# Order of the score matmuls in the sliding-window attention of a hybrid decoder step

**Trace summary.** One profiled execution on the slowest core, in us unless ns is written; L12 is line 12 of the kernel. 1 busy time (PEld: TensorE's weight loads), 2 busy tenths in 40 slices (PEclk: granted clock), 3 DMA queues, 4 the chain that ended last, 5 costly groups with the idle time before them and its releaser, 6 DMA issues.

```text
span 2043.4 us, 29998 instructions
## 1 busy us (share of the span) xinstructions
PE 1846.2 (90%) x10358; PEld 1515.2 (74%) x10358; DVE 1193.8 (58%) x1710; ACT 830.3 (41%) x1501; POOL 303.4 (15%) x320
## 2 busy tenths in 40 slices
PE   4599999999999999999979899339999999999965
PEld 3488888888888888888865688327777777777742
DVE  4365557555565555655546233557777777777716
ACT  2343334333343333433322122206666666666623
POOL 2211112111121111211110011320000000000024
PEclk8799999999999999999987699659999999999977
DMA  5820006000050003300028623638999999999954
GB/s 208 270 68 27 27 17 185 27 27 27 7 181 28 26 27 100 102 27 27 17 95 297 222 103 106 241 126 305 399 399 398 397 399 399 399 397 399 369 193 177
DMA packets 177466, 370.20 MB, mean 181 GB/s; under 512 B 22080, under 2 KB 67856, under 8 KB 177208
## 3 DMA queue, kind: packets, MB, share of 16 engines
q1 hardware_dynamic: 162864, 320.75, 43.5%
q0 software_dynamic: 9968, 32.35, 4.2%
q10 hardware_dynamic: 4608, 16.78, 2.0%
HBM read 320.49 MB, written 59.67 MB: 186 GB/s over the span
## 4 chain that ended last, share of the span: by engine, by line
PE 79%; issue 9%; DVE 6%; DMA 2%; ACT 2%; POOL 2%; POOLq 0%; SPq 0%; ACTq 0%; DVEq 0%
PE PS L1701 14%; PE PS L1750 14%; PE PS L1703 14%; PE PS L1702 14%; PE PS L1995 5%; PE PS L1708 2%; PE PS L1789 2%; PE PS L1826 2%; PE PS L1825 1%; PE PS L1851 1%; PE PS L1858 1%; PE PS L1808 1%; PE PS L1815 1%; PE PS L1816 1%; PE PS L1817 1%
## 5 line engine op out<-in xcount | busy, mean ns | idle before, releaser
L1568 DVE TENSOR_TENSOR wm_lo<-raw,wm_hi 128x2048 fp32r<-128x2048 f32 x156 | 352.0, 2289 | 147.3 <-ACT wm_hi L1132 147.3
L1750 PE MATMUL PS<-hT,wn 128*128 128x128 f32 x2880 | 333.3, 277 | 0.0
L1132 ACT CAST wm_hi<-raw 128x2048 fp32r<-128x2048 f32 x160 | 301.7, 1908 | 75.3 <-PE PS L1703 75.3
L1750 PEld LDWEIGHTS PS<-hT,wn 128*128 128x128 f32 x2880 | 326.4, 193 | 4.5 <-issue 0.2
L1701 PE MATMUL PS<-w_hi,hT_hl 128*128 128x512 f32 x576 | 234.3, 407 | 7.8 <-DVE hT_hl L1270 5.4
L1703 PE MATMUL PS<-w_hi,hT_hl 128*128 128x512 f32 x576 | 227.8, 395 | 0.0
L1702 PE MATMUL PS<-w_lo,hT_hl 128*128 128x512 f32 x576 | 227.7, 395 | 0.0
L1701 PE MATMUL PS<-wm_hi,xT_hi 128*128 128x512 f32 x512 | 203.8, 398 | 3.1 <-DVE xT_lo L1633 3.1
L1703 PE MATMUL PS<-wm_hi,xT_lo 128*128 128x512 f32 x512 | 201.1, 393 | 0.0
L1702 PE MATMUL PS<-wm_lo,xT_hi 128*128 128x512 f32 x512 | 200.6, 392 | 0.0
L1324 DVE SCALAR_TENSOR_TENSOR Sc<-PS,bias 128x512 f32<-128x512 f32 (+1 forms) x72 | 44.2, 655 | 181.5 <-PE PS L1789 181.5
(11 more groups left out here) (329 smaller groups left out, 3029.4 us busy)
## 6 DMA issues: line engine op xcount, KB each, us to landing
raw<-in_w_gate SPq DMA_DIRECT2D x64, 1024.0 KB, 9.7
raw<-in_w_up SPq DMA_DIRECT2D x64, 1024.0 KB, 10.5
raw<-in_w_down SPq DMA_DIRECT2D x64, 1024.0 KB, 10.8
hT<-hT_dram SPq DMA_DIRECT2D x36, 512.0 KB, 3.2
braw<-in_w_in SPq DMA_DIRECT2D x16, 1024.0 KB, 11.1
obuf_dram<-yb ACTq DMA_DIRECT2D x32, 512.0 KB, 6.8
obuf_dram<-h_dram SPq DMA_DIRECT2D x2, 4608.0 KB, 25.5
h_dram<-hn SPq DMA_DIRECT2D x9, 512.0 KB, 6.2
```

What stands on the lines that cost most here:

```text
L1132: act.copy(wm_hi[:, j], raw[:, j]).then_inc(m_hi[j // 4], 1)
L1568: dve.tensor_tensor(wm_lo[:, j], raw[:, j], BF(wm_hi[:, j]), ALU.subtract).then_inc(m_lo[j // 4], 1)
L1750: last = pe.matmul(out, wn[:, k, c:c + P], hT(k), start=(k == 0), stop=(k == KC - 1))
```

**Timings so far.**

- median of 3: 2048.7 us (2045.19 to 2048.91)
- the profiled execution: 2045.19 us, span 2043.4 us
- mean granted TensorE clock: 0.944 of full
- TensorE busy (matmul): 1846.2 us, 90% of the span
- VectorE busy: 1193.8 us, 58%
- ScalarE busy: 830.3 us, 41%
- GpSimd busy: 303.4 us, 15%
- chain of waits, share of TensorE: 79%
- of it, line of the score matmuls (L1789): 2%

**Task.**

```python
HEAD_DIM = 64; ATT_KV_HEADS = 4; GQA_GROUP = 4; WINDOW = 128; ATT_BLOCK = 128
kk = jnp.concatenate([prev(kb), kb], axis=2)          # previous and own block of keys
vv = jnp.concatenate([prev(vb), vb], axis=2)
scores = jnp.einsum('nbqkgd,nbckd->nbkgqc', qb, kk).astype(jnp.float32) * (HEAD_DIM ** -0.5)
scores = scores + rel_bias_for(dist, rel_bias)
p = sink_softmax(scores, mask[None, :, None, None], sinks)
o = jnp.einsum('nbkgqc,nbckd->nbqkgd', p.astype(v.dtype), vv)
```

**Patch.** The eight score matmuls of a step (four in the first step of a group) are the same, with the same operands and destinations, in another order. Before, the half of the partitions is the innermost loop, so that consecutive matmuls alternate between the halves. After, the half is the outermost loop: four matmuls on partitions 0 to 63, then four on 64 to 127; within a half, two consecutive ones use the same queries, with the previous and then the own block's keys.

```diff
                 pe.wait_ge(b_kd, 16 * (n + 1))
                 pe.wait_ge(b_pc, upto(n - 1))
                 pe.wait_ge(b_pd, upto(n - 1))
-                for c in range(2):
-                    for keys in ((1 - s, s) if not first else (s,)):
-                        for half in range(2):
-                            r = slice(half * HD, (half + 1) * HD)
-                            k0 = c * 2 * P + (P if keys == s else 0)
-                            last = pe.matmul(PS[:, half, k0:k0 + P], qa[r, c, :], ka[keys][r, :], start=True, stop=True)
+                for half in range(2):
+                    r = slice(half * HD, (half + 1) * HD)
+                    for c in range(2):
+                        if not first:
+                            pe.matmul(PS[:, half, c * 2 * P:c * 2 * P + P], qa[r, c, :], ka[1 - s][r, :], start=True, stop=True)
+                        last = pe.matmul(PS[:, half, c * 2 * P + P:(c + 1) * 2 * P], qa[r, c, :], ka[s][r, :], start=True, stop=True)
                 last.then_inc(b_sc, 1)
```

**Estimate beforehand.** TensorE was taken to bound the group loop (stage B), with nothing hiding added time. Full and first steps, 32 x 0.65 + 4 x 0.2 = 21.6 us, on 2048 us gave 2070 us, range 2060 to 2078.

**Outcome.** The edit cost 0.83% of the run time.

| | before | after |
|---|---|---|
| median | 2047.39 us (2045.19 to 2048.91, 4 runs) | 2063.98 us (2062.24 to 2065.47, 4 runs) |
| ratio | | 1.0083, interval 1.007 to 1.0094 |
| span of the profiled execution | 2043.4 us | 2058.3 us |

What follows compares the result with a forecast made beforehand.

Steps and rivals of the forecast that it cites:

- TensorE bounds the stage, and nothing hides the loss: Group loop (stage B, 937 us): TensorE busy 929.91 us, waits 7.1 us; anything added to its queue lengthens the run.
- The 59 ns pace before means two matmuls at once: Score matmuls of a step: 15 gaps share 0.89 us, read as eight inner gaps at 107 ns and seven almost free.
- A full step loses six gaps, 0.65 us: Scores of 32 full steps: one of seven neighbouring pairs still crosses halves, six gaps become about 0.11 us, +0.65 us each.
- A first step loses 0.2 us: Scores of the four first steps: three crossings between halves become one, +0.2 us each.
- The two terms together: Stage B, full and first steps summed: 32 x 0.65 + 4 x 0.2 = 21.6 us.
- The rival, that half-height matmuls go at 59 ns alone: Score matmuls: neighbours never overlapped, time stays 2048 us or falls to 2046 us; within 0.2% 0.10, faster 0.03.

**Why the prediction was right, and where its sum was too large.**

The kernel went from 2047.39 to 2063.98 us because the score matmuls lost half of their overlap on the two halves of TensorE's array. Each uses 64 of 128 rows. With the halves alternating, eight of them take 1.09 us a step; with four on one half and then four on the other they take 1.64 us; 32 full steps make 17.5 us, against about 17 us measured. With full-height work put between the two groups of four, so that nothing can overlap, the four of one half alone took 1.16 us, as long as the eight had, and the kernel took 2090.66 us against 2046.51. That shows the overlap to be the cause.

- **TensorE bounds the stage, and nothing hides the loss.** This was right. TensorE is busy 929.91 of 937 us there before and 948.08 of 955 us after, at granted clock 1.00 (2.4 GHz) both times; its waits on VectorE in that stretch went from 7.1 to 6.9 us. VectorE got the scores later (its waits for them grew from 181.5 to 198.7 us), but all of TensorE's queue behind them moved along.
- **The 59 ns pace before means two matmuls at once.** This was right, though the records do not lie as the prediction had them. It counted eight gaps of 107 ns inside the matmuls and seven almost free ones between neighbours. The records of a step start in eight pairs, 6 ns apart, one of each half, with 0.21 us between the first two pairs and 0.11 us between the others. Both sums give 0.89 us, and that is luck: the first gap happens to be as long as two others. The Trainium skill, "TensorE: Matmul & The Clock Gate", Part 3, has matmuls of small K run concurrently when they lie in distinct row groups; the traces agree (1.16 us for four of a half alone, 1.16 us for eight on both). By the same page of the Trainium skill, section "Why this matters for your kernels", a single one of small K takes as long as one of full K; the traces agree (0.11 us from record to record on half the rows alone, and 0.11 us on all rows).
- **A full step loses six gaps, 0.65 us.** This term was too large: it measured 0.55 us. The prediction let only neighbours in program order overlap, so that one crossing of the seven would be left and three of the four hidden matmuls would come to light, 0.22 us each. In fact the upper half's first matmul started 554 ns in, with the third lower one, and ahead of the fourth lower one (772 ns), which stands before it in the program. So two stayed hidden, not one, which saved 0.22 us. Against that the upper half, starting late, paid its own long first gap, 0.21 us where 0.11 us is steady, which the prediction did not have: 0.65 - 0.22 + 0.10 gives about the 0.55 us measured.
- **A first step loses 0.2 us.** This was wrong: it lost nothing (0.72 us for eight records before and after). With two matmuls on each half, the upper half's first starts 13 ns after the lower half's first, ahead of the second; where the halves had lines of their own, in the order of threes with the same first steps, it was 14 ns.
- **The two terms together.** 21.6 us were forecast and about 17 came: the full steps account for 3.3 us less (17.5 for 20.8), the first steps for 0.8. The predicted time, 2070 us, was 6 us above the median; the remaining 1 to 2 us are the base, 2048.7 us from three runs where four gave 2047.39.
- **The rival, that half-height matmuls go at 59 ns alone,** is refuted: alone on their half their records start 0.11 us apart.
- **A rival that the prediction did not name: the halves also write different PSUM banks, so it could be the banks that overlap.** For full-height work this is excluded: transposes of 128 columns start 0.11 us apart in the kernel before, in one bank as with the banks in turn. For half-height matmuls no run parts the bank from the half.

How far a matmul can start ahead was shown by two more orders. With two matmuls on one half and then two on the other in turn, the halves stayed nearly together, a step took 1.19 us and the kernel 1.0009 times as long as before (0.9995 to 1.0023). With three on one half, three on the other, and then one each, the upper half started 0.33 us in, with the second lower matmul, a step took 1.42 us and the kernel 1.0057 times as long. In every one of these orders a matmul started ahead of one waiting matmul of the other half, and never of two. With three and with four in a row a step takes 1.09 us plus the start of the first upper matmul: 1.09 + 0.33 and 1.09 + 0.55. Whether that limit counts matmuls or instructions, of which an f32 matmul makes several, these runs don't tell. "TensorEngine Tiling (Array Packing)" in the Trainium skill, section Tiling Modes, lets different tiles execute their loads and matmuls in parallel, and the traces agree. The Trainium skill, "TensorE: Matmul & The Clock Gate", Part 3, also says that matmuls start in strict program order; here they don't (554 ns ahead of 772 ns), and the measurement decides.

Open are the beat that the upper half loses with two matmuls in turn, 0.10 us a step, which the times don't resolve, and whether two half-height matmuls in one bank could overlap.

**What to carry to other kernels.**

Where matmuls use 64 rows and can lie on either half, let the halves alternate, or at most go in runs of two; this was measured for f32 matmuls of 128 columns whose halves write different PSUM banks. Read the pace, not the length, of a record: four matmuls and eight took the same 1.16 us, and 59 ns between records of 128 f32 columns could only be two at once, as full-height ones came every 0.11 us. On an engine that is busy 99% of a stage, such an overlap is worth its whole time: 17 us of 2047 for an order, and 44 us where it was lost altogether, the changes to and from full-height work included.

**What the runs showed of the hardware.**

TensorE started matmuls out of program order across the two halves of its array: ahead of one waiting matmul of the other half (554 ns before 772 ns with four in a row; 331 ns before 548 ns with three). The first record gap of a half that had stood idle was 0.21 us, and 0.11 us from then on, but for one gap of 0.21 us in the middle of the upper half's records with two in a row. From the last full-height record to the first half-height one it was 0.33 us from start to start, where the full-height records came at 0.23 us; from a full-height transpose to a half-height matmul it was 0.20 us, where transposes came at 0.11 us.
